# Sums of squares of the norms: one float32 matmul, or three bf16 parts

## The diff under test

For 28 of the 32 norms VectorE splits `nacc` into three bf16 parts: it copies it to bf16, subtracts that from `nacc`, copies the rest, subtracts again, and copies what is left. TensorE multiplies each part by a bf16 matrix of ones, and the three products add up in the same bank. The four norms of the NX and DT stages (the first N1, two N2 and the last NF) keep the float32 matmul.

```diff
+    whole = [st_["norm"] for st_ in plan if st_["kind"] in ("NX", "DT")]
+
+    def whole_before(q):
+        return sum(norm_no[nm] < q for nm in whole)
...
+        split = sb("split", [128, 3, T], BF16)
+        onesb = sb("onesb", [128, 128], BF16)
...
             def token_sums(nm):
                 q = norm_no[nm]
-                e.wait_ge(v_add, 7 * q + 7)
                 if q >= 1:
                     e.wait_ge(a_nln, q)
-                e.matmul(bank(7), lhsT=onesf[:], rhs=nacc[:, q % 2, :], start=True, stop=True).then_inc(p_sum, 1)
+                if nm in whole:
+                    e.wait_ge(v_add, 7 * q + 7)
+                    e.matmul(bank(7), lhsT=onesf[:], rhs=nacc[:, q % 2, :], start=True, stop=True).then_inc(p_sum, 1)
+                else:
+                    for k in range(3):
+                        e.wait_ge(v_split, 5 * (q - whole_before(q)) + (1, 3, 5)[k])
+                        ins = e.matmul(bank(7), lhsT=onesb[:], rhs=split[:, k, :], start=(k == 0), stop=(k == 2))
+                    ins.then_inc(p_sum, 1)
...
                 e.tensor_tensor(out=nacc[:, q % 2, :], in0=nacc[:, q % 2, :], in1=nsq[:, m % 2, :],
                                 op=ALU.add).then_inc(v_add, 1)
+                if c == NDC - 1 and nm not in whole:
+                    parts(q)
+
+            def parts(q):
+
+                n = 5 * (q - whole_before(q))
+                left = nacc[:, q % 2, :]
+                e.wait_ge(v_add, 7 * q + 7)
+                e.wait_ge(p_sum, q)
+                for k in range(3):
+                    if k > 0:
+                        e.wait_ge(v_split, n + 2 * k - 1)
+                        e.tensor_tensor(out=left, in0=left, in1=split[:, k - 1, :], op=ALU.subtract).then_inc(v_split, 1)
+                        e.wait_ge(v_split, n + 2 * k)
+                    e.tensor_copy(out=split[:, k, :], in_=left).then_inc(v_split, 1)
...
+            e.memset(onesb[:], 1.0).then_inc(v_set, 1)
```

More of the change, by code:

```diff
@@ L228, in build_program @@
         v_hid, v_res, v_mres = sem("v_hid"), sem("v_res"), sem("v_mres")
-        v_add, v_h = sem("v_add"), sem("v_h")
+        v_add, v_h, v_split = sem("v_add"), sem("v_h"), sem("v_split")
         v_tree, v_dT, v_qk, v_bias, v_o = sem("v_tree"), sem("v_dT"), sem("v_qk"), sem("v_bias"), sem("v_o")
@@ L233, in build_program @@
         bank = lambda b: ps[:, b * 512:(b + 1) * 512]
-        SETUP = 4
+        SETUP = 5
         TREE = (2, 3, 4, 5)
@@ L503, in out_projection @@
                         out_mm(dc, fc, fc == 0, fc == 7)
-            e.wait_ge(v_set, 2)
+            e.wait_ge(v_set, 3)
             for s_, st_ in enumerate(plan):
```

## What the kernel has to compute

```python
def rmsnorm(x, g):
    xf = x.astype(jnp.float32)
    y = xf * lax.rsqrt(jnp.mean(xf * xf, axis=-1, keepdims=True) + EPS)
    return (y * g.astype(jnp.float32)).astype(x.dtype)

# x: (8, 4096, 1024) float32; D_FF = 2816
x = x + 0.5 * swiglu_ffn(rmsnorm(x, ffn1_norm), ...)      # norm N1
x = x + hybrid_mixer(rmsnorm(x, mix_norm), ...)           # norm NM
x = x + 0.5 * swiglu_ffn(rmsnorm(x, ffn2_norm), ...)      # norm N2
x = rmsnorm(x, final_norm)                                # norm NF
```

## The kernel as it stood

| what | value |
| --- | --- |
| time, median of 3 | 2437.01 us (2435.65 to 2437.11) |
| profiled execution: time, span | 2433.66 us, 2432.1 us |
| spans of the 8 cores | 2423.7 to 2432.1 us |
| PE busy | 2355.5 us, 97% |
| DVE busy | 974.7 us, 40%, 1542 instructions |
| ACT busy | 875.4 us, 36% |
| L313, L321, L342 matmuls | 666.4, 661.4, 640.0 us |
| granted TensorE clock, mean of core 7 | 0.994 |

### Profiler output for the unedited kernel

How to read it: one execution, slowest core, us unless ns; L and a number is a source line. 1 busy time by engine, 2 the same in 40 slices (tenths; PEclk the granted TensorE clock), 3 DMA queues, 4 the chain that set the end, 5 groups by cost and what they waited for, 6 DMA issues and landing times.

```text
span 2432.1 us, 32731 instructions; the slowest of 8 cores (2423.7 to 2432.1 us)
## 1 busy us (share of the span) xinstructions
PE 2355.5 (97%) x11104; PEld 1044.2 (43%) x11104; DVE 974.7 (40%) x1542; ACT 875.4 (36%) x1276; POOL 80.1 (3%) x152
## 2 busy tenths in 40 slices
PE   6999999998999999999999999999999999999997
PEld 2444344443434444444444444444444444443443
DVE  2244445533335334353334534345243452424532
ACT  2223435622236322463224622255223552225421
POOL 1000000000000000000000000000000000000000
PEclk9999999999999999999999999999999999999999
DMA  9999798799998999757684454433554334543343
GB/s 180 160 185 187 126 158 159 129 197 204 190 206 162 200 241 222 189 143 212 204 219 142 142 189 168 169 113 127 181 188 156 107 133 175 159 155 107 128 147 122
DMA packets 61616, 406.38 MB, mean 167 GB/s; under 512 B 7184, under 2 KB 7312, under 8 KB 27280
## 3 DMA queue, kind: packets, MB, share of 16 engines
q0 software_dynamic: 21424, 133.47, 34.0%
q1 hardware_dynamic: 40032, 270.81, 32.8%
HBM read 480.05 MB, written 57.67 MB: 221 GB/s over the span
## 4 chain that ended last, share of the span: by engine, by line
PE 86%; DMA 8%; ACT 3%; issue 2%; DVE 1%; ACTq 0%; POOL 0%; SPq 0%; DVEq 0%; POOLq 0%
PE ps L342 23%; PE ps L313 23%; PE ps L321 23%; DMA wr<-wgu 4%; PE ps L487 4%; PE ps L461 3%; PE ps L377 2%; PE ps L413 2%; PE ps L448 2%; DMA scratch<-wr 2%; PE ps L393 1%; ACT rr L601 1%; DMA wr<-wout 1%; PE ps L270 1%; DMA wr<-wd 1%
## 5 line engine op out<-in xcount | busy, mean ns | idle before, releaser
L313 PE MATMUL ps<-hT,wr 128*128 128x512 bf16 x2800 | 666.4, 381 | 13.5 <-DMA wr<-wgu 11.7
L321 PE MATMUL ps<-hT,wr 128*128 128x512 bf16 x2800 | 661.4, 379 | 0.0
L342 PE MATMUL ps<-hid,wr 128*128 128x512 bf16 x2816 | 640.0, 380 | 6.4 <-DMA wr<-wd 6.4
L716 DVE TENSOR_TENSOR hid<-sg,ps 128x512 bf16<-128x512 f32 x352 | 242.1, 688 | 855.4 <-PE ps L321 779.5
L553 ACT ACTIVATE sg<-ps 128x512 f32<-128x512 f32 x352 | 210.1, 597 | 864.0 <-PE ps L313 863.7
L313 PEld LDWEIGHTS ps<-hT,wr 128*128 128x128 bf16 x2800 | 274.1, 98 | 354.9 <-issue 33.0
L321 PEld LDWEIGHTS ps<-hT,wr 128*128 128x128 bf16 x2800 | 273.9, 98 | 330.9 <-issue 2.9
L342 PEld LDWEIGHTS ps<-hid,wr 128*128 128x128 bf16 x2816 | 274.4, 98 | 323.7 <-issue 16.7
L535 ACT ACTIVATE nsq<-xt 128x512 f32<-128x512 f32 x224 | 140.3, 627 | 289.7 <-DVE xt L775 231.9
L622 ACT ACTIVATE PT<-ps,gd 128x1024 bf16<-128x1024 f32 (+3 forms) x156 | 167.4, 1079 | 128.7 <-DVE ps L855 128.5
L775 DVE SCALAR_TENSOR_TENSOR xt<-ps,xt 128x512 f32<-128x512 f32 x128 | 88.5, 691 | 243.3 <-PE ps L342 242.3
(11 more groups left out here) (74 smaller groups left out, 966.9 us busy)
## 6 DMA issues: line engine op xcount, KB each, us to landing
wr<-scratch SPq DMA_DIRECT2D x134, 1024.0 KB, 4.9
wr<-wgu POOLq DMA_DIRECT2D x74, 1024.0 KB, 16.2
wr<-scratch SPq DMA_DIRECT2D x74, 704.0 KB, 4.1
wr<-wd POOLq DMA_DIRECT2D x54, 704.0 KB, 9.7
scratch<-wr SPq DMA_DIRECT2D x28, 1024.0 KB, 14.3
xt<-x SPq DMA_DIRECT2D x7, 2048.0 KB, 17.4
y<-xt SPq DMA_DIRECT2D x7, 2048.0 KB, 11.7
scratch<-wr SPq DMA_DIRECT2D x16, 704.0 KB, 9.4
```

The costliest lines, as they stand in the source:

```text
L313: ins = e.matmul(bank(j % 2), lhsT=w[:, 0, c, lo:lo + 128], rhs=h[:, c, :], start=(c == 0), stop=(c == NDC - 1))
L321: ins = e.matmul(bank(2 + j % 2), lhsT=w[:, 1, c, lo:lo + 128], rhs=h[:, c, :], start=(c == 0), stop=(c == NDC - 1))
L342: ins = e.matmul(bank(dc % 2), lhsT=w[:, fc, :], rhs=hid[:, fc, :], start=(fc == 0), stop=(fc == NFC - 1))
L716: e.tensor_tensor(out=hid[:, j, :], in0=sg[:, j % 2, :], in1=bank(2 + j % 2), op=ALU.mult).then_inc(v_hid, 1)
```

## Expected

The prediction took TensorE to bound the kernel from 740 us on, with DMA landings 26% of the chain before. Savings of 4.3 and 1.3 us, less 0.8, gave 4.8 us: 2432.2 us, range 2429.5 to 2436.5.

## Timing with the edit

Change in run time: -0.26%.

The kernel now takes 2431.46 us (median) against 2436.61 us for the kernel before, measured again beside it. The ratio is 0.9974 with an interval of 0.9965 to 0.9984, so about 6.3 us less, 3.9 to 8.5.

What follows compares the result with a forecast made beforehand.

Steps and rivals of the forecast that it cites:

- Each changed sum saves 0.21 us: In each of the 28 changed norms, three bf16 matmuls (0.65 us) replace the 0.86 us float32 sum, saving about 0.21 us.
- Twenty late sums give 4.3 us: Twenty changed sums lie after 740 us, where TensorE bounds the kernel, and together save 4.3 us.
- The eight early sums give three quarters of theirs, 1.3 us: Eight changed sums lie in the stretch with DMA on the chain and give perhaps three quarters of their saving, 1.3 us.
- 0.8 us is lost to waits and weight loads: Across the changed sums on TensorE, 0.8 us is taken off the gain for added waits and weight loads.
- VectorE's five instructions cost 3.5 us a norm and stay in its slack: VectorE, busy 40% of the span, gains 3.5 us per norm, some 98 us in all; gate/up slack holds the five.
- the tightest stage: The norm summed inside the down projection: parts end near 1198.6 us, ahead of the sum at 1199.43.
- the residual slips: In the down projection, VectorE's residual starts 1.3 us later, but TensorE needs it only some 5 us later.
- The rival: waits between the three matmuls stop their overlap, and the kernel takes 2445 us: In the sums, each matmul takes 0.38 us, a sum 1.14, 0.28 more; kernel about 2445 us; chance of slower 0.08.

## Looking back

### Why the prediction was right

**The main cause, shown.** The gain is TensorE's issue time for the sums. A float32 matmul over 512 tokens holds TensorE for 0.86 us, four slots of 0.216 us; three bf16 matmuls hold it for 0.65. In the last 1600 us of the run TensorE bounds the kernel, and there the 20 changed sums took 4.0 us off the stretch from the eleventh sum to the last, which was 1605.0 us long and is now 1601.0. With a fourth bf16 matmul in each sum the stretch was 1605.3 us, and with only one it was 1594.0; with the float32 matmul kept and VectorE's five instructions added it was 1605.2. So the time follows the number of matmuls and hardly anything else; only with one matmul does a second limit show, ScalarE in the projection stages. The Trainium skill, "FP8 and Floating Point Precision", section "TensorE Precision Notes", says that a true float32 matmul is four passes through the array; the trace agrees, 0.86 us against 0.216, though it records such a matmul as two instructions.

**Point by point.**

- *Each changed sum saves 0.21 us.* Right: 0.86 us became 0.65.
- *Twenty late sums give 4.3 us.* Nearly: they gave 4.0, because one interval between two sums lost 0.32 us once VectorE's instructions were added, with the float32 sum kept as well as with three matmuls.
- *The eight early sums give three quarters of theirs, 1.3 us.* Roughly, but not evenly. The stretches behind five of the eight (four sums between 110 and 400 us, one at 713) are each 0.21 us shorter, 1.05 us in all, and when the early sums were each made 1.73 us longer, the same five stretches took all of it. The other three sums lie between 490 and 640 us, where weights on their way make 75% of the chain of waits (500 to 715 us), and there nothing of the lengthening showed. How much of what is won before that stretch survives it is not shown: with the eight longer sums the eleventh sum came 6.7 us later, of 13.8, but that figure is loose by two or three us.
- *0.8 us is lost to waits and weight loads.* Wrong, and worked out from no row: the three matmuls with their three waits follow one another at 0.216 us, and the sum takes 0.65 us, as three slots should.
- *VectorE's five instructions cost 3.5 us a norm and stay in its slack.* Right in kind and somewhat too high: a cast takes 0.43 us and a subtraction 0.69, and the chain about 3.1 us. In the tightest stage the parts end 0.86 us ahead of TensorE's sum (0.8 was forecast, from an end at 1198.6 us; its own 3.5 us behind the last add's end at 1194.91 give 1198.4, which changes nothing), and the residual slips by 1.17 us, where 1.3 was forecast, without a gap between the matmuls around the sum. The Trainium skill, "VectorE: DVE Perf Modes", section "The perf-mode tier table", gives a float32 copy in SBUF twice the rate of an operation on two float32 tensors. The trace goes the same way, 0.43 us for a cast against 0.69 for a subtraction, but by 1.6 times and not twice; here the copy also casts to bf16, and one operand of the subtraction is bf16.
- *The rival: waits between the three matmuls stop their overlap, and the kernel takes 2445 us.* It did not happen, as the run of matmuls across waits in the kernel before had suggested.

The sum came to 4.8 us off, forecast as 2432.2 us; 2431.46 us was measured. The mechanism and its largest term are shown: the late 4.0 us. The early sums should give up to 1.05 us more, and the remainder of the measured 6.3 us (3.9 to 8.5) can't be told from scatter. That the sum came so near is in part luck: its late and early terms were together about 0.5 us too high, and the 0.8 us that it took off for waits was never lost.

### What to carry to other kernels

A float32 matmul in a kernel bound by TensorE costs four bf16 slots for the same columns, so splitting its float32 operand into bf16 parts pays if they are three or fewer and an engine with slack makes them in time. The other operand must be exact in bf16, as the ones are here; otherwise it has to be split too, and the products become more. Price such a saving in slots, distance from start to start, and count only those in stretches where the chain runs through that engine. Where another chain is close behind, as ScalarE's root in the projection stages, it caps the saving: with one matmul in place of the float32 one, those sums gave 0.22 us at most, while the others gave 0.64.

### What the runs showed of the hardware

A float32 matmul of 128x128 by 512 columns takes 0.86 us from its start to the next one's, as much as four bf16 matmuls in its place. Three or eleven bf16 matmuls into one bank, each of the first three behind a wait on a semaphore, keep the 0.216 us from start to start. A delay of one VectorE instruction by 0.35 us appeared in a single interval of the run once five instructions a norm had been added; its cause is not known.
